# A depthwise convolution in 32 by 32 tiles of the array, its norm moved beside the second softmax, and output weights loaded and split in two halves

## Chip, cores and metric

The kernel runs on 1 core of one Trainium2 chip. The metric is the device time of one execution in microseconds (us). Lower is better. The time before the change is the median of 3 runs.

## What is computed

Two transformer-like blocks on 256 tokens of width 1024, all in float32. The first block is the one that the change touches. Its mixer, cut to what matters:

```python
h = rms_norm(x, norm_mix) * (1 + sc_a) + sh_a           # sc, sh, g: six parts of silu(c) @ w_ada + b_ada
conv_val, conv_gate, c_q, c_kv, k_rope = split(h @ w_in)
u  = conv_val * sigmoid(conv_gate)                      # 256 tokens x 512 channels
dw = depthwise_causal_conv(u, conv_w, width 31) + conv_b
y_conv = silu(layer_norm(dw, conv_ln_g, conv_ln_b))
y_attn = mla_attention(c_q, c_kv, k_rope, ...)          # 8 heads, 2 blocks of 128 queries, softmax
x = x + g_a * (concat(y_conv, y_attn) @ w_out)          # then a mixture of experts with sc_f, sh_f, g_f
```

After it come a mixture of 32 experts, and a second model of two layers with large dense products. None of that is changed.

## The kernel before, in words

Activations lie transposed, channels on the 128 partitions and the 256 tokens along the free axis; 512 channels are four groups of 128 (`KC` = 4). There is one hand-written program for each engine (`tensor_program` from L432, `scalar_program` L1117, `vector_program` L1550, `gpsimd_program` L2322, `sync_program` L406). The order of the work on each engine is the order written there, and engines meet at counting semaphores (`wait_ge`, `then_inc`). Nothing reorders it.

**Weights.** `weight_stream` (L124) lists all weight pieces of up to 1 MB in the order in which SyncE loads them, into a ring of four buffers `raw` (L410 to L424). A piece can be loaded when the piece four places ahead of it has been used up: a projection weight (`split`) when ScalarE has written its rounded half `w_hi` (L1130) and VectorE the rest `w_lo` (L1561), a piece of `w_ada` when TensorE has multiplied it. `w_ada` is 12 groups of two pieces. Groups 0 to 3 come first, groups 4 to 11 after the weights of the attention (L159), then the four pieces of `w_out` (L160). The `w_hi`, `w_lo` and `raw` buffers lie where the expert buffers `expert_w` lie later.

**Modulation.** `ada_group(g)` (L525) multiplies a column of silu(c), broadcast to 32 columns, with two pieces; its four products per piece write to four different groups of 32 output partitions (L532). ScalarE copies the result out (`copy_ada`, L1160, L1164), `ada_columns(g)` (L538, L541) turns it into columns, and `modulation_end` (L1611) adds the bias when all groups are there.

**Convolution.** `conv_taps` (L639) is a product on TensorE per tap and channel group: the 128 by 128 diagonal matrix of the tap's weights, times the 256 shifted tokens (L648), accumulated over 31 taps in banks 6 and 0. GpSimd builds each tap's four diagonals from the identity and the weights (`tap`, L2342, L2349) in a ring of two. Every fourth tap is followed by one ada group. `background(n)` puts n taps between the steps of the attention: after the sums for the key norms (L691), in the loop over pairs of heads (L704), between scores, softmax and transposes of either query block (L718, L729), and the rest at the end (L746).

**Attention.** Sums of squares (L676, L685), roots on VectorE and ScalarE (`token_roots`, L1569), then a loop over four pairs of heads: VectorE makes diagonals of the key roots (L1740), TensorE spreads them and rotates the queries (L699, L701), VectorE and GpSimd scale and rotate (L1746, L1749, L2372, L1754). Then for each of the two query blocks: scores (L714), mask and maximum on VectorE (L1763, L1767, L1772 to L1777), `Exp` on ScalarE (L1256), the division on VectorE (L1780, L1783), transposes on TensorE (L725), copies on ScalarE (L1269). Last the values (L738 to L742), copied and split by VectorE and ScalarE (L1788, L1151, L1608).

**Norm and output.** When all is done: the convolution's bias (L1797), the mean over channels (L752, L1801), the split of `w_out` (L1130, L1561), centring and squares (L1806, L1147), their sum on GpSimd (L2331), the first half of the output products (L435 to L437, called by `two_column_products` L466), `conv_norm` (L765; L502, L521), scaling with gain (L1812), `Silu` and split (L1286, L1151, L1608), and the second half. The rest of `w_out` follows, then the mixture.

Of the kernel before, what the change touches and what calls it, by code (L numbers as in the profile page):

```python
# [62 lines left out]
C_END = C_SEL + 1  # L63
# [26 lines left out]
VEC_C = [("conv_w", CONV_K * KC)]  # L90
# [33 lines left out]
def weight_stream():  # L124
# [34 lines left out]
    ada(range(4, 12))  # L159
    for j in range(4):  # L160
        columns(("out", j), "w_out", j * CW)
    for i in range(2):
# [15 lines left out]
def build(nc, a, consts, out):  # L178

    ctx = ExitStack()  # L180
    with ctx:
# [106 lines left out]
        tap_made, tap_used = signal("tap_made"), signal("tap_used")  # L288
# [33 lines left out]
        ring = [hid[:, n, :].rearrange("p (c m) -> p c m", c=KC) for n in range(2)]  # L322
        CONV_BANK = (6, 6, 0, 0)
# [82 lines left out]
        def sync_program(L):  # L406
            L.dma_start(x_tok, a["x"].rearrange("(t p) d -> p t d", p=P)).then_inc(
                x_in.sem, x_in.up("x", 16))
            for i, (_, _, k, width, _) in enumerate(entries):
# [4 lines left out]
                if i == E["ffn1_0", "unit", 2]:  # L414
                    L.wait_ge(moe.pe.sem, moe.pe.at(("down", N_PAIRS - 1)))
                if j >= 0 and entries[j][4]:
# [15 lines left out]
        def tensor_program(T_):  # L432
# [142 lines left out]
            for n, group in ((1, VEC_B), (2, VEC_C), (3, VEC_D)):  # L575
# [63 lines left out]
            def conv_taps():  # L639
                for k in range(CONV_K):  # L640
                    start = PAD - (CONV_K - 1) + k
                    if k == 0:
                        T_.wait_ge(attn.pool.sem, attn.pool.at("pad"))
                        T_.wait_ge(attn.dve.sem, attn.dve.at(("u", 1)))
                        T_.wait_ge(attn.act.sem, attn.act.at(("k", 3)))
                    T_.wait_ge(tap_made.sem, tap_made.at(k))
                    for c in range(KC):
                        last = T_.matmul(pair(CONV_BANK[c])[:, c % 2, :], ring[k % 2][:, c, :],  # L648
                                         u_pad[:, c, start:start + T],
                                         start=k == 0 and c % 2 == 0, stop=k == CONV_K - 1,  # L650
                                         skip_group_check=True)
                    last.then_inc(tap_used.sem, tap_used.up(k))
                    if k % 4 == 0:
                        g = 4 + k // 4
                        if g == 4:
                            T_.wait_ge(attn.dve.sem, attn.dve.at("k_sums"))
                        else:
                            ada_columns(g - 1)
                        ada_group(g, 5)
                    yield  # L660

            steps = conv_taps()

            def background(n):
                for _ in range(n):
                    next(steps, None)
# [15 lines left out]
            for t in range(TT):  # L682
                for h in range(HEADS):
                    c = t * HEADS + h
                    T_.matmul(bank[5][:, c:c + 1], k_sq[0:NOPE, h, t * P:(t + 1) * P],  # L685
                              ones[0:NOPE, 0:1], start=True, stop=True)
                c = TT * HEADS + t
                last = T_.matmul(bank[5][:, c:c + 1], k_rope_sq[:, t * P:(t + 1) * P],
                                 ones[0:ROPE, 0:1], start=True, stop=True)
            last.then_inc(attn.pe.sem, attn.pe.up("k_sums"))  # L690
            background(3)  # L691


            for j in range(HEADS // 2):
                b, b2 = (1, 2)[j % 2], (3, 4)[j % 2]
                T_.wait_ge(attn.dve.sem, attn.dve.at(("k_diag", j)))
                if j < 2:
                    T_.wait_ge(attn.act.sem, attn.act.at(f"v{j}"))
                T_.matmul(pair(b)[0:QK], ones[:, 0:QK], squares[:, 2 * j:2 * j + 2, :],  # L699
# [4 lines left out]
                background(1)  # L704


            T_.wait_ge(attn.dve.sem, attn.dve.at("scale"))
            for t in range(TT):
# [9 lines left out]
                background(6)  # L718
                T_.wait_ge(attn.dve.sem, attn.dve.at(("prob", t)))
                for kt in range(t + 1):  # L720
# [8 lines left out]
                    background(4)  # L729
# [3 lines left out]
            for j in range(HEADS // 2):  # L733
# [11 lines left out]
                background(1)  # L745
            background(CONV_K)  # L746
            ada_columns(11)
# [1828 lines left out]
```

## Time and profile before

| | us |
|---|---|
| median of 3 runs | 1612.41 |
| lowest, highest | 1611.44, 1616.75 |
| the profiled execution | 1617.86 |
| its span, first to last instruction | 1616.4 |
| mean granted TensorE clock | 0.951 |

The span is what the instructions cover; the execution's own time is 1.5 us longer, for what lies around it. All rows below are from this one execution. In rows of groups and of the timeline, PE is TensorE's matmul, PEld its weight load, DVE VectorE, ACT ScalarE, POOL GpSimd and SP SyncE. A float32 product appears as two matmul records, each with a weight load. A line gives engine, line of the kernel, operation, what is written and read, the shape, and the count. PEclk of 1.00 is 2.4 GHz, 0.50 is 1.2 GHz.

### The profile page before, as it was taken

Reading aid. Unit: us, or ns where it says so; the run is one execution under the profiler, and the core shown is the slowest. Engines: PE = TensorE matmul, PEld = TensorE weight load, DVE = VectorE, ACT = ScalarE, POOL = GpSimd, SP = SyncE. Lnnn points to the kernel's source line nnn. Section 1 sums busy time; section 2 is a strip of 40 time slices with the busy share of each in tenths; the row PEclk is TensorE's granted clock in tenths of the full one; section 3 lists DMA queues with packets and bytes.
Section 4 is the critical chain, followed back from the end, with each engine's and each line's share of the span. In section 5 each row is a group of like instructions: output and inputs, shape, how many; then the busy total and the mean of one; then the engine's idle time right before and its main releaser. Section 6 shows DMA issues by size and latency. Waiting matters only on the chain.

```text
span 1616.4 us, 21211 instructions
## 1 busy us (share of the span) xinstructions
PE 1476.8 (91%) x8602; PEld 1175.0 (73%) x8602; DVE 933.1 (58%) x1429; ACT 672.4 (42%) x973; POOL 125.6 (8%) x142
## 2 busy tenths in 40 slices
PE   5798987799999989999996699999799998999995
PEld 2775767444444448888896688888788888888885
DVE  2524234522322147886675778876678866788663
ACT  2430224121111136555535545555355555555542
POOL 1003311000000110000000010001010003100001
PEclk7888988899999999999999799999999999999997
DMA  7412535499999034555642145545435554355520
GB/s 287 195 52 104 203 119 224 186 411 421 421 420 411 2 157 169 196 195 194 256 157 78 39 169 191 196 174 204 157 128 199 189 197 188 120 199 190 196 110 27
DMA packets 45429, 312.38 MB, mean 193 GB/s; under 512 B 6995, under 2 KB 7124, under 8 KB 8468
## 3 DMA queue, kind: packets, MB, share of 16 engines
q1 hardware_dynamic: 42320, 305.02, 48.4%
q10 hardware_dynamic: 1476, 4.59, 0.7%
q0 software_dynamic: 1536, 1.42, 0.3%
q8 instruction: 68, 1.11, 0.3%
q14 instruction: 29, 0.24, 0.0%
HBM read 335.13 MB, written 1.05 MB: 208 GB/s over the span
## 4 chain that ended last, share of the span: by engine, by line
PE 72%; ACT 9%; DVE 9%; issue 8%; DMA 1%; POOL 1%; ACTq 0%; POOLq 0%; DVEq 0%
PE psum L462 21%; PE psum L463 11%; PE psum L845 9%; ACT w_hi L1130 5%; PE psum L881 4%; PE psum L435 4%; PE psum L436 3%; PE psum L437 3%; PE psum L648 3%; PE psum L821 2%; PE psum L894 2%; DVE w_lo L1561 2%; ACT hid L1370 2%; PE psum L532 1%; PE psum L1021 1%
## 5 line engine op out<-in xcount | busy, mean ns | idle before, releaser
L462 PE MATMUL psum<-a_both,w_hi 128*128 128x512 f32 x1408 | 497.8, 398 | 8.1 <-DVE a_both L1608 8.1
L1561 DVE TENSOR_TENSOR w_lo<-raw,w_hi 128x2048 fp32r<-128x2048 f32 x168 | 381.8, 2286 | 135.2 <-ACT w_hi L1130 135.2
L463 PE MATMUL psum<-a_both,w_lo 128*128 128x256 f32 x1408 | 395.7, 281 | 0.0
L1130 ACT ACTIVATE w_hi<-raw 128x2048 fp32r<-128x2048 f32 x168 | 316.6, 1900 | 47.7 <-PE psum L437 45.7
L462 PEld LDWEIGHTS psum<-a_both,w_hi 128*128 128x128 f32 x1408 | 265.3, 188 | 71.1 <-issue 9.1
L463 PEld LDWEIGHTS psum<-a_both,w_lo 128*128 128x128 f32 x1408 | 267.3, 190 | 0.1
L462 PE MATMUL psum<-h_all,w_hi 128*128 128x512 f32 x704 | 244.8, 391 | 2.1 <-DVE h_all L2062 2.1
L435 PE MATMUL psum<-a_both,w_hi 128*128 128x256 f32 (+1 forms) x560 | 167.6, 299 | 53.8 <-issue 20.8
L463 PE MATMUL psum<-h_all,w_lo 128*128 128x256 f32 x704 | 198.5, 282 | 0.0
L436 PE MATMUL psum<-a_both,w_hi 128*128 128x256 f32 (+1 forms) x560 | 165.5, 295 | 0.0
L437 PE MATMUL psum<-a_both,w_lo 128*128 128x256 f32 (+1 forms) x560 | 165.2, 295 | 0.0
L435 PEld LDWEIGHTS psum<-a_both,w_hi 128*128 128x128 f32 (+1 forms) x560 | 114.3, 204 | 56.9 <-issue 36.7
L462 PEld LDWEIGHTS psum<-h_all,w_hi 128*128 128x128 f32 x704 | 132.1, 188 | 30.4 <-DVE h_all L2062 2.7
L845 PE MATMUL psum<-expert_w,arena 128*64 128x512 f32 x640 | 140.8, 592 | 0.8 <-DVE arena L1977 0.8
L463 PEld LDWEIGHTS psum<-h_all,w_lo 128*128 128x128 f32 x704 | 133.1, 189 | 0.0
L2331 POOL TENSOR_TENSOR dense_squares<-dense_squares 128x256 f32<-128x256 f32 x63 | 51.7, 820 | 965.9 <-ACT dense_squares L1147 962.5
L1378 ACT ACTIVATE h_all<-hid 128x256 fp32r<-128x256 f32 x88 | 36.8, 419 | 194.3 <-DVE hid L2081 194.3
L436 PEld LDWEIGHTS psum<-a_both,w_hi 128*128 128x128 f32 (+1 forms) x560 | 114.1, 204 | 0.1
L437 PEld LDWEIGHTS psum<-a_both,w_lo 128*128 128x128 f32 (+1 forms) x560 | 114.1, 204 | 0.1
L845 PEld LDWEIGHTS psum<-expert_w,arena 128*64 128x64 f32 x640 | 45.9, 137 | 92.1 <-issue 90.8
L2008 DVE SCALAR_TENSOR_TENSOR h_lo<-psum,arena,h_hi 128x512 fp32r<-128x512 f32 x40 | 28.2, 746 | 90.3 <-ACT h_hi L1345 90.3
L881 PE MATMUL psum<-expert_w,arena 128*64 128x512 f32 x320 | 73.1, 598 | 1.9 <-ACT arena L1333 1.9
(336 smaller groups left out, 1670.7 us busy)
## 6 DMA issues: line engine op xcount, KB each, us to landing
raw<-in_stream SPq DMA_DIRECT2D x191, 1024.0 KB, 4.8
expert_w<-in_experts SPq DMA_DIRECT2D x96, 1024.0 KB, 12.2
arena<-in_bands ACTq DMA_DIRECT2D x1, 3840.0 KB, 13.2
arena<-in_x SPq DMA_DIRECT2D x1, 1024.0 KB, 6.0
out<-arena SPq DMA_DIRECT2D x2, 512.0 KB, 2.6
raw<-in_stream SPq DMA_DIRECT2D x1, 768.0 KB, 6.3
raw<-in_stream SPq DMA_DIRECT2D x1, 640.0 KB, 7.6
arena<-in_window_means POOLq DMA_DIRECT2D x1, 544.0 KB, 4.1
```

The lines of the kernel that those rows point to most:

```text
L435: T_.matmul(dst, wh, xh, start=first, stop=False, skip_group_check=not check)
L436: T_.matmul(dst, wh, xl, start=False, stop=False, skip_group_check=not check)
L437: return T_.matmul(dst, wl, xh, start=False, stop=last, skip_group_check=not check)
L462: T_.matmul(bank[b][:, :], wh, x, start=first, stop=False, skip_group_check=True)
L463: return T_.matmul(bank[b][:, 0:T], wl, x[:, 0:T], start=False, stop=last, skip_group_check=True)
L648: last = T_.matmul(pair(CONV_BANK[c])[:, c % 2, :], ring[k % 2][:, c, :], u_pad[:, c, start:start + T], start=k == 0 and c % 2 == 0, stop= ...
L845: last = T_.matmul(bank[0][n * SLOTS:(n + 1) * SLOTS, :], chosen[g % 2][:, k, c0 + n * SLOTS:c0 + (n + 1) * SLOTS], w[:, k, :], start=k == ...
L881: last = T_.matmul(bank[2 + half][n * SLOTS:(n + 1) * SLOTS, :], hidden_t[p % 2][:, k, n * SLOTS:(n + 1) * SLOTS], w[:, k, half * 512:(hal ...
L1130: S.activation(w_hi[n % N_SPLIT][:, 0:size], raw[i % N_RAW][:, 0:size], ACT.Copy).then_inc(hi_made.sem, hi_made.up(i))
L1378: S.activation(h_all[:, u, 0:T], h[:, 0, :], ACT.Copy).then_inc(st.act.sem, st.act.up(("hid_hi", u)))
L1561: V.tensor_tensor(w_lo[n][:, 0:size], raw[i % N_RAW][:, 0:size], w_hi[n][:, 0:size].bitcast(F32), ALU.subtract).then_inc(lo_made.sem, lo_m ...
L2331: G.tensor_tensor(sq[:, 0, :], sq[:, 0, :], sq[:, k, :], ALU.add).then_inc(st.pool.sem, st.pool.up((key, k)))
```

## The change

- The 128 by 128 diagonals go, and GpSimd's work on them. A new input `taps` (2 MB) holds for each channel group and tap a 32 by 32 diagonal for each of the four groups of 32 partitions. It is loaded by SyncE into buffers that the split weights do not need then, after the last use of the weight `gate23` and before the first piece of ada group 4.
- Each tap of each channel group is now four products of 32 rows by 32 columns (`conv_chunk`): row group r holds channels 32r to 32r+31, the column group is the tap's number modulo 4, and each row group writes to a bank of its own (0, 5, 6, 7). After a chunk of 31 taps, ScalarE copies the four banks out (`copy_parts`), four more products with stacked identities add the four column groups (`conv_sum`), and ScalarE copies the sum with the bias (`copy_conv`, before on VectorE).
- The chunks stand at fixed places: chunk 0 after the key sums, chunks 1 and 2 in the loop over pairs of heads, chunk 3 after the second block's scores.
- The sums for the key norms share bank 4 with those for the queries, and VectorE waits for both. Two diagonals of the key roots are made ahead of the loop, the others inside it.
- Ada groups 4 to 11 no longer run every fourth tap: 4 to 6 stand around the second softmax, 7 and 8 after the values, 9 to 11 after the norm's root.
- The norm: mean on TensorE before the second block's transposes, its copy on VectorE between maximum and division of the second block, centring, sums and scaling on GpSimd, squares on ScalarE before it copies the second block's transposes, the gain in the `Silu`'s scale.
- The pieces of `w_out` stand in the stream as two after ada group 7 and two after group 11; the first is split before the values are copied, the second after ada group 7, the last two after group 11. `conv_norm` between the halves of the output products goes.
- The constants get 32 more columns, and one of four small transposes and copies at the start goes (the tap weights).

```diff
+    for j, groups in ((0, range(4, 8)), (2, range(8, 12))):
+        ada(groups)
         columns(("out", j), "w_out", j * CW)
+        columns(("out", j + 1), "w_out", (j + 1) * CW)
...
+                if i == E["ada", 4, 0]:
+                    L.wait_ge(w_used.sem, w_used.at(E["gate23"]))
+                    L.dma_start(expert_w[by_slot[1]][:, SLOT:], a["taps"]).then_inc(
...
+            def conv_chunk(c):
+                if c == 0:
+                    T_.wait_ge(attn.pool.sem, attn.pool.at("pad"))
+                    T_.wait_ge(attn.dve.sem, attn.dve.at(("u", 1)))
+                    T_.wait_ge(attn.act.sem, attn.act.at(("k", 3)))
+                    T_.wait_ge(taps_in.sem, 16)
+                else:
+                    T_.wait_ge(attn.act.sem, attn.act.at(("conv", c - 1)))
                 for k in range(CONV_K):
                     start = PAD - (CONV_K - 1) + k
+                    out_at = slice(k % 4 * 32, k % 4 * 32 + 32)
+                    for r in range(4):
+                        at = slice(32 * r, 32 * r + 32)
+                        last = T_.matmul(pair(TAP_BANK[r])[out_at, 1, :], taps[at, c, k, :],
+                                         u_pad[at, c, start:start + T], start=k < 4,
+                                         stop=k + 4 >= CONV_K, skip_group_check=True)
+                last.then_inc(attn.pe.sem, attn.pe.up(("parts", c)))
+
+            def conv_sum(c):
+                T_.wait_ge(attn.act.sem, attn.act.at(("parts", c)))
+                for r in range(4):
+                    last = T_.matmul(pair(0)[32 * r:32 * r + 32, 0, :],
+                                     cst[:, C_STACK:C_STACK + 32], parts[:, c, r, :], start=True,
+                                     stop=True, skip_group_check=True)
+                last.then_inc(attn.pe.sem, attn.pe.up(("conv", c)))
...
-            background(3)
+            conv_chunk(0)
             for j in range(HEADS // 2):
...
+                else:
+                    T_.wait_ge(attn.dve.sem, attn.dve.at(("q_sin", j - 2)))
...
-                background(1)
+                if j % 2 == 0:
+                    conv_sum(j // 2)
+                else:
+                    conv_chunk(1 + j // 2)
...
+            scores(0)
+            conv_sum(2)
+            T_.wait_ge(attn.act.sem, attn.act.at(("conv", 2)))
+            next_ada(4)
+            turn_probabilities(0)
+            scores(1)
+            ada_columns(4)
+            conv_chunk(3)
+            conv_sum(3)
+            ada_group(5, 5)
+            next_ada(6)
+            T_.wait_ge(attn.act.sem, attn.act.at(("conv", 3)))
+            for c in range(KC):
+                last = T_.matmul(pair(6)[:, 0, :], ones[:, :], conv[:, c, :], start=c == 0,
+                                 stop=c == KC - 1)
+            last.then_inc(mix.pe.sem, mix.pe.up("mean"))
+            turn_probabilities(1)
...
+            next_ada(7)
+            T_.wait_ge(mix.pool.sem, mix.pool.at(("conv", KC - 1)))
...
+            next_ada(8)
+            spread_root(mix, "conv", 6)
+            for g in range(9, 12):
+                next_ada(g)
             ada_columns(11)
...
             T_.wait_ge(mix.dve.sem, mix.dve.at("mod"))
...
-            two_column_products(("out", 0), ("out", 1), 1, 2, wait_y, (4, 5, 6, 7, 0, 1, 2, 3),
-                                conv_norm)
+            two_column_products(("out", 0), ("out", 1), 1, 2, wait_y, (4, 5, 6, 7, 0, 1, 2, 3))
```

ScalarE's new order:

```diff
+            for c in range(2):
+                copy_parts(c)
+                copy_conv(c)
+            copy_parts(2)
...
+            copy_conv(2)
+            copy_ada(4, 5)
+            exponentials(0, s0)
+            copy_probabilities(0)
+            copy_parts(3)
+            exponentials(1, s1)
+            copy_conv(3)
+            copy_ada(5, 5)
+            copy_ada(6, 5)
+            for c in range(KC):
+                S.wait_ge(mix.pool.sem, mix.pool.at(("centred", c)))
+                S.activation(conv_squares[:, c, :], conv[:, c, :], ACT.Square).then_inc(
+                    mix.act.sem, mix.act.up(("conv", "sq", c)))
+            copy_probabilities(1)
+            splits(E["out", 0])
             for j in range(HEADS // 2):
                 S.wait_ge(attn.dve.sem, attn.dve.at(("y", j)))
                 hi(attn, "y_hi", KC + j, normed[:, KC + j, :])
+            copy_ada(7, 5)
+            splits(E["out", 1])
+            root(mix, "conv")
+            copy_ada(8, 5)
...
+            for g in range(9, 12):
+                copy_ada(g, 5)
+            splits(E["out", 3])
```

VectorE and GpSimd:

```diff
-            V.wait_ge(attn.pe.sem, attn.pe.at("q_sums"))
+            V.wait_ge(attn.pe.sem, attn.pe.at("k_sums"))
             token_roots(attn, "q", bank[4][:, 0:2 * HEADS], QK, roots16)
...
+                if t:
+                    V.wait_ge(mix.pe.sem, mix.pe.at("mean"))
+                    V.tensor_scalar(mean, pair(6)[:, 0, :], 1.0 / CONV_CH, None,
+                                    ALU.mult).then_inc(mix.dve.sem, mix.dve.up("mean"))
                 V.wait_ge(attn.act.sem, attn.act.at(("exp", t, HEADS - 1)))
...
             d = mix.dve
+            splits(E["out", 0])
+            sum_squares_start(mix, "conv", KC, 6)
+            splits(E["out", 1])
+            sum_squares_end(mix, "conv", 6)
             modulation_end(mix, 4, 8)
...
             for c in range(KC):
                 lo(mix, "y_lo", c, conv[:, c, :], "y_hi")
+            splits(E["out", 3])
...
+            G.wait_ge(mix.dve.sem, mix.dve.at("mean"))
+            for c in range(KC):
+                G.tensor_tensor(conv[:, c, :], conv[:, c, :], mean, ALU.subtract).then_inc(
+                    mix.pool.sem, mix.pool.up(("centred", c)))
...
+            G.wait_ge(mix.dve.sem, mix.dve.at(("conv", "rstd")))
+            for c in range(KC):
+                G.tensor_tensor(conv[:, c, :], conv[:, c, :], rstd, ALU.mult).then_inc(
+                    mix.pool.sem, mix.pool.up(("scaled", c)))
```

## Rows read from the trace of the kernel before

**Rows 1.** By stretch: length; busy of PE, PEld, DVE, ACT, POOL; clock; DMA share; GB/s.

```profile
118.00:123.00 5.00, 5.00 (x17) 2.87 (x20) 2.34 (x12) 0.22 (x1) 1.04 (x1) 0.50 0.00 0
151.50:225.00 73.50, 71.07 (x449) 55.77 (x447) 18.75 (x43) 16.22 (x46) 25.89 (x25) 1.00 0.45 172
252.20:256.40 4.20, 4.20 (x20) 4.20 (x21) 1.55 (x5) 3.23 (x7) 0.00 (x0) 0.50 0.00 0
```

**Rows 2.** Chain of waits from 118 to 225 us, shares by line.

```profile
by line: PE psum L648 48.0%; PE psum L532 14.7%; PE psum L699 5.5%; PE psum L714 5.3%; PE psum L541 5.1%; DVE arena L1754 5.0%; PE psum L701 4.6%; POOL arena L2372 3.6%; PE psum L725 2.6%; DVE arena L1740 1.3%; issue 1.0%; DVE a_both L1608 
```

**Rows 3.** TensorE's timeline: taps, ada products, values by half, scores, output products.

```profile
88.60 0.28 PE L437 MATMUL psum<-a_both,w_lo 128*128 128x256 f32 x1
117.94 3.78 PE L648 MATMUL psum<-arena,hid 128*128 128x256 f32 x8
141.61 1.10 PE L699 MATMUL psum<-arena,ones 128*96 128x512 f32 x2
155.17 2.05 PE L714 MATMUL psum<-arena 96*128 96x128 f32 x16 [2.43 <-DVE vec L1757]
161.40 1.92 PE L532 MATMUL psum<-raw,small 128*32 128x512 f32 x16
163.25 7.18 PE L648 MATMUL psum<-arena,hid 128*128 128x256 f32 x32
221.94 0.32 PE L738 MATMUL psum<-arena 128*64 128x128 f32 x1
222.04 0.27 PE L740 MATMUL psum<-arena 128*64 128x128 f32 x1
224.39 0.38 PE L742 MATMUL psum<-arena 128*64 128x128 f32 x2
238.22 0.55 PE L435 MATMUL psum<-a_both,w_hi 128*128 128x256 f32 x1 [3.07 <-DVE w_lo L1561]
246.00 0.28 PE L437 MATMUL psum<-a_both,w_lo 128*128 128x256 f32 x1
252.05 0.58 PE L435 MATMUL psum<-a_both,w_hi 128*128 128x256 f32 x1 [2.56 <-DVE a_both L1608]
271.26 0.28 PE L437 MATMUL psum<-a_both,w_lo 128*128 128x256 f32 x1
```

**Rows 4.** ScalarE, VectorE and GpSimd: timeline of the softmax, splits and norm.

```profile
142.36 1.28 ACT L1256 ACT_TABLE_LOAD   x1
164.34 2.44 DVE L1783 TENSOR_SCALAR arena<-arena,small 128x128 f32<-128x128 f32 x8
223.75 0.43 DVE L1608 TENSOR_TENSOR a_both<-normed,a_both 128x256 fp32r<-128x256 f32 x1 [0.48 <-ACT a_both L1151]
227.47 0.43 DVE L1608 TENSOR_TENSOR a_both<-normed,a_both 128x256 fp32r<-128x256 f32 x1 [0.48 <-ACT a_both L1151]
227.35 7.29 ACT L1130 ACTIVATE w_hi<-raw 128x2048 fp32r<-128x2048 f32 x4
233.48 8.89 DVE L1561 TENSOR_TENSOR w_lo<-raw,w_hi 128x2048 fp32r<-128x2048 f32 x4
242.74 1.43 ACT L1147 ACTIVATE arena<-hid 128x256 f32<-128x256 f32 x4 [8.10 <-DVE hid L1806]
243.65 2.49 POOL L2331 TENSOR_TENSOR arena<-arena 128x256 f32<-128x256 f32 x3 [17.85 <-ACT arena L1147]
```

**Rows 5.** Groups from 118 to 225 us: count, busy us, mean ns, idle before.

```profile
L648 PE MATMUL psum<-arena,hid 128*128 128x256 f32 x248 | 58.4, 389 | 0.0
L1256 ACT ACTIVATE arena<-arena,small,vec 128x256 f32<-128x256 f32 x8 | 4.7, 588 | 6.5 <-DVE small L1777 6.5
L1256 ACT ACTIVATE arena<-arena,small,vec 128x128 f32<-128x128 f32 x8 | 3.8, 479 | 16.5 <-DVE small L1777 16.5
```

**Rows 6.** DMA issues in the same stretch: count, KB each, median us to landing.

```profile
raw<-in_stream SPq DMA_DIRECT2D x16, 1024.0 KB, 6.2
```

**Rows 7.** GB/s in 40 slices from 258 to 300 us, while the experts' weights load.

```profile
GB/s 16 0 78 195 398 429 429 437 414 429 445 406 437 429 437 414 429 414 406 437 414 421 414 429 429 414 406 445 406 414 453 273 39 0 0 0 0 0 0 0
```

More of the change, by code:

```diff
@@ L321, in build @@
         k_sq = wide[:, 0:HEADS * T].rearrange("p (h t) -> p h t", h=HEADS)
-        ring = [hid[:, n, :].rearrange("p (c m) -> p c m", c=KC) for n in range(2)]
-        CONV_BANK = (6, 6, 0, 0)
+        TAP_BANK = (0, 5, 6, 7)
+        by_slot = {(first_split + s) % N_SPLIT: s for s in range(4)}
+        taps = expert_w[by_slot[1]][:, SLOT:].rearrange("p (c k m) -> p c k m", c=KC, m=32)
+        parts = expert_w[by_slot[0]][:, SLOT:].rearrange("p (c r t) -> p c r t", c=KC, r=4)
+        conv_squares = dense_squares[:, KC:2 * KC, :]
         kr = mean[0:QK, :]
@@ L574, in tensor_program @@
             T_.wait_ge(head.dve.sem, head.dve.at("angle"))
-            for n, group in ((1, VEC_B), (2, VEC_C), (3, VEC_D)):
+            for n, group in ((1, VEC_B), (3, VEC_D)):
                 r = sum(count for _, count in group)
@@ L640, in conv_taps @@
                 for k in range(CONV_K):
                     start = PAD - (CONV_K - 1) + k
[L642 to L666, printed above, removed]
+                    out_at = slice(k % 4 * 32, k % 4 * 32 + 32)
@@ L703, in tensor_program, with scores @@
                     attn.pe.sem, attn.pe.up(("q_turned", j)))
[L704 to L708 removed]
+                if j % 2 == 0:
+                    conv_sum(j // 2)
+                else:
+                    conv_chunk(1 + j // 2)
+            def scores(t):
                 keys = (t + 1) * P
@@ L744, in tensor_program @@
                 last.then_inc(attn.pe.sem, attn.pe.up(("y", j)))
-                background(1)
-            background(CONV_K)
-            ada_columns(11)
-            T_.wait_ge(mix.dve.sem, mix.dve.at(("conv", KC - 1)))
-            for c in range(KC):
-                last = T_.matmul(pair(5)[:, 0, :], ones[:, :], conv[:, c, :], start=c == 0,
-                                 stop=c == KC - 1)
-            last.then_inc(mix.pe.sem, mix.pe.up("mean"))
+            next_ada(7)
+            T_.wait_ge(mix.pool.sem, mix.pool.at(("conv", KC - 1)))
+            for t in range(TT):
+                last = T_.matmul(bank[6][:, t:t + 1], conv_squares[:, 0, t * P:(t + 1) * P],
+                                 ones[:, 0:1], start=True, stop=True)
+            last.then_inc(mix.pe.sem, mix.pe.up(("conv", "sum")))
+            next_ada(8)
+            spread_root(mix, "conv", 6)
+            for g in range(9, 12):
+                next_ada(g)
+            ada_columns(11)
             T_.wait_ge(mix.dve.sem, mix.dve.at("mod"))
@@ L1675, in vector_program @@
             V.wait_ge(head.pe.sem, head.pe.at("vec_bcd"))
-            for n, group in ((1, VEC_B), (2, VEC_C), (3, VEC_D)):
+            for n, group in ((1, VEC_B), (3, VEC_D)):
                 r = sum(count for _, count in group)
@@ L1732, in vector_program, with key_diagonals @@
             token_roots(attn, "k", sums_k, QK, roots_k)
-            for j in range(HEADS // 2):
-                b, b2 = (1, 2)[j % 2], (3, 4)[j % 2]
-                V.wait_ge(d.sem, d.n)
+            def key_diagonals(j):
+                V.wait_ge(d.sem, d.at(("k", "roots")))
                 V.wait_ge(attn.pe.sem, attn.pe.at(("ckv", "sum")))
@@ L2505, in band_rows, with tap_rows @@
     return bands.reshape(P, 2 * KR * 3 * P)
+def tap_rows(inputs):
+    import numpy as np
+    w = np.asarray(inputs["conv_w"])[0]
+    taps = np.zeros((P, KC, CONV_K + 1, 32), np.float32)
+    for p in range(P):
+        taps[p, :, 0:CONV_K, p % 32] = w[:, p::P].T
+    return taps.reshape(P, KC * (CONV_K + 1) * 32)
 def window_means():
```

145 lines of the change are left out of this document (49 added, 96 removed).

## The prediction

> **What bounds the kernel now.** I read the times by stretch first, to see which stage the edits touch and whether an engine fills it. From 151.5 to 225 us TensorE is busy 71.07 of 73.5 us at full clock, while VectorE has 18.75 and ScalarE 16.22 [rows 1]. The stage is bound by TensorE. The chain of waits over 118 to 225 us says by what: 48.0% of those 107 us, or 51 us, are the tap products of L648, and 14.7% the ada products [rows 2]. So the attention does not wait for its own steps; it waits for convolution taps put between them. The timeline then gives prices: 32 tap records (four taps) take 7.18 us, 0.22 us a record [rows 3], and the groups count 248 records [rows 5], 31 taps times four channel groups times two passes. What follows the stage is serial too: the first output product starts at 238.22 us, the first half of the first two column blocks ends at 246.28, the second starts only at 252.05, behind the norm, and the last output product ends at 271.54 [rows 3]. I take 118.0 us (first tap) and 271.5 us as the ends of what changes.
>
> **One chunk of the new convolution.** A channel group has 31 taps times four row groups, 124 products or 248 records of 256 columns, 992 records in all, four times today's. Whether that is a gain hangs on how many of the 16 tiles of 32 by 32 run together. The trace shows four column groups together: an ada group is 16 records of 512 columns, each twice a tap record, 0.44 us, so 7.0 us one after the other; it takes 1.92 us [rows 3]. A waiting second pass does not hold back another column group either: of the products of the values, the second half's first record (L738, 221.94) starts before the first half's (L740, 222.04), which is earlier in the program [rows 3]. Four row groups together no row shows. The bounds: with all 16 tiles, the fullest has 8 taps times two passes, 16 x 0.22 = 3.5 us, with fill 3.7; with column groups alone, 248 x 0.22 / 4 = 13.6 us, as much as today. I take 3.7, nearest to the ada row, since independence of tiles is what that row shows, and keep both ends.
>
> The Trainium skill (TensorE: Matmul & The Clock Gate, Part 3, Measured speedup vs the span model) gives 10.6 times for 16 such tiles, not 16. By it, 992 x 0.22 = 218 us become 20.6, or 5.1 us a chunk, and the sum below would be 5.8 us smaller.
>
> **The path after the change, step by step.** To 118.0 us nothing moves. SyncE's new wait for `gate23` ends at 88.9 us [rows 3]; behind it stand the taps (2 MB) and ada pieces that today load earlier. The 2 MB land within some 9 us (6.2 for a piece of 1 MB [rows 6], 2.5 more for the second at the 420 GB/s of [rows 7]), 20 us before chunk 0 needs them, and ada group 4 is first used near 143. Cost nothing; its cover is 20 us. The shared bank makes VectorE start the query roots after the key sums; that is under chunk 0. The larger constants and the missing small transpose lie before 40 us and are taken at nothing, from a loss of 0.5 us to a gain of 0.5.
>
> 1. Chunk 0 starts at 118.0. The clock there is 0.50 until 123 [rows 1], where 5 us do the work of 2.5: it ends at 124.6.
> 2. Four pairs of spread and rotation, each 512 columns in two passes: 4 x 0.22 = 0.9 us, 1.10 with its tail [rows 3]; eight are 7 us; chunks 1 and 2, 7.4; two `conv_sum` of 0.5 (half of one ada group's piece). Sum 15.4, less 0.2 of overlap: chunk 2 ends at 139.8. Today VectorE's last step keeps TensorE waiting 2.43 us here [rows 3]; now it lies under chunk 2's 3.7. ScalarE's copies (1.43 for four [rows 4]) lie under the next pair. Scores start at 139.8, not 155.2: **15.4 us gained**.
> 3. First softmax. A new queue: ScalarE must copy the third sum and ada group 4 before the exponentials. Scores 2.05, sum and its copy 0.9, ada 1.9, copy 0.6 (an estimate, 512 columns where 256 take 0.36 [rows 4]), table load 1.28 [rows 3, 4]: 146.7. Exponentials 3.8, division 2.44 [rows 4, 5], transposes 0.9 (2.6% of the chain's 107 us for three sets [rows 2]), first copy and handovers 1.0: 154.9. Second scores, twice as many keys, are 4.1 at full clock; TensorE has idled 8 us before, so I take 5.0: 160.
> 4. ada columns 0.8 (5.1% of the chain for seven groups [rows 2]), chunk 3 with some slow clock 4.0: 165. ScalarE copies its parts (1.5) ahead of the second exponentials (4.7 [rows 5]); behind these stand copies of sum and ada 5: 172.4. That wait costs at most the 5 us of columns and chunk, since VectorE's maximum runs meanwhile.
> 5. A second new wait: VectorE's division of the second block stands behind the mean, which stands behind ada columns 0.8, ada 6 1.9 and its product 2.5 on TensorE: 178. Division 2.4, transposes 2 x 0.9. On ScalarE the squares (1.43) wait for GpSimd's centring (four at 0.83 [rows 4]), and four copies of the transposes wait for the squares: 183.9. Values, 2.8 (221.94 to 224.77 [rows 3]): first pair ready at 184.8, but ScalarE first splits `w_out`'s first piece, 1.9 [rows 4]. Copy and split of the values, 1.24 a pair (223.75 to 227.47 is three [rows 4]), end at 190.4.
> 6. VectorE: first `w_lo` 2.3, roots with ScalarE's second split (1.9) and a table load ahead of them, diagonals, second `w_lo` 2.3: 197.3.
> 7. **Late next: the loads.** Piece 1 of ada 9 goes into the buffer of `w_out`'s second piece, so SyncE holds it and all behind it until 197.3. Five pieces follow (ada 9.1 to 11.1): about 5.0 for the first (the 6.2 of [rows 6] is a median over pairs, whose second waits 2.5), and 4 x 2.5: 212.3. Last products, copy, columns, route: 5.0. Output products start at 217.3, not 238.2: **20.9 gained**. GpSimd's scaling, `Silu` and splits of the convolution end before, near 200.
> 8. Output products take 33.3 us today. The hole for the norm goes, 252.05 - 246.28 = 5.8, and the second slow stretch, 4.2 us at 0.50 [rows 1], costs 2.1 less. 25.4 remain: end at 242.7, not 271.5. **28.8 gained in all.**
>
> After that nothing changes: the experts' loads hang on the same output products as before and keep their distance to their use.
>
> The profiled execution took 1617.86 us, 5.4 above the median, and I subtract from either: 1589.1 of its own time, 1583.6 as a median.
>
> **Rivals.**
> - **Passes in pairs**, chance 0.12. If the second pass of a product holds back the next row group of its own column group, each product costs one pass: 124 x 0.22 / 4 = 6.8 us a chunk. Four times 3.1 more: 16.4 gained, 1596.0. For it: both passes of a tile stand side by side in the program; no row has two row groups. Against it: the ada row, where this does no harm across columns.
> - **Row groups one after the other: slower**, chance 0.12. Then a chunk is 13.6, four times 9.9 more, all four on the path since the attention waits for each: 39.6 - 28.8 = 10.8 lost, 1623.2. This is also the case in which the change doesn't do what it says. It decides from 3.7 + 28.8 / 4 = 10.9 us a chunk.
> - **Strict program order**, chance 0.03. If a matmul could not start before the one ahead of it, all second passes would block: 124 x 0.22 = 27.3 a chunk, 94 more, 65.6 lost, 1678. The value rows speak against it [rows 3]. The Trainium skill (same page, Part 3, The mechanism) says that matmuls keep strict program order; by that the time would be this one, and the trace of before does not agree, 221.94 standing ahead of 222.04.
> - **Hidden anyway**, chance 0.04: chunks near 10 us, or waits of steps 3 to 5 that grow with the slow clock until nothing is left; 1612.
>
> **How the numbers follow.** The forecast has 0.65. Its own range: with full clock everywhere in steps 3 to 5 some 6 us more are gained, 1577; with 1.2 GHz through scores, chunk 3, mean and values some 9 us less, 1593. The remaining 0.04 is a stage shorter still, if the last loads overlap better than in step 7: under 1576. The whole range, 1576 to 1603, takes in the forecast and the pairs, and leaves out about 0.2. A measurement of this kernel tells 0.3%, 4.8 us, from no change. Faster: 0.65 + 0.12 + 0.04 = 0.81; same 0.04; slower 0.15.
>
> **What would show it.** In the profile after: about 992 records on the chunk's line, or slightly fewer if some are missing, with chunks of some 3.7 us (6.8, 13.6 or 27 for the rivals); the second block's scores near 155, four chunks done near 165; ScalarE idle before the second exponentials until the parts of chunk 3 are copied; VectorE waiting for the mean ahead of the division; SyncE's wait for the second `w_lo` and 420 GB/s behind it; the output products in one piece from near 217. Wrong would be: chunks over 10 us, first output product after 238, or loads that land long before their use, so that not they but a wait of steps 3 to 6 sets the start.

## The result, and the profile after

The changed kernel takes 1607.13 us (median of 20 runs, 1599.4 to 1611.91), the kernel before 1616.63 beside it (20 runs, 1610.81 to 1621.39): a ratio of 0.9941, 95% interval 0.9926 to 0.9955, or 9.5 us faster. The forecast was 1583.6 with a range from 1576 to 1603. The sign was right; of the 28.8 us forecast a third came. The forecast was reckoned from a median of three runs (1612.41); twenty give 4.2 us more, which shifts its level, not the gain.

The profiled execution took 1607.0 us, 10.9 less than the 1617.86 of before. The last output product ended at 271.54 us [rows 3]; now it ends at 260.41, 11.1 sooner. So the whole difference lies in the stage that the prediction walked through, and its steps can be checked one by one. Most of it came at the end: 8.0 of the 11.1 us lie in the output products themselves (7.9 forecast), and only 3.2 ahead of them (20.9 forecast). TensorE's timeline of the changed kernel (start, length, line, what is written and read, count, in brackets the idle time before):

```profile
117.66 7.69 PE L662 MATMUL psum<-arena,expert_w 32*32 32x256 f32 x248
...
129.63 3.64 PE L662 MATMUL psum<-arena,expert_w 32*32 32x256 f32 x171
133.87 1.97 PE L662 MATMUL psum<-arena,expert_w 32*32 32x256 f32 x77 [0.60 <-issue]
...
140.11 5.58 PE L662 MATMUL psum<-arena,expert_w 32*32 32x256 f32 x248
145.62 2.05 PE L730 MATMUL psum<-arena 96*128 96x128 f32 x16
...
158.64 1.97 PE L742 MATMUL psum<-cst,arena 128*128 128x128 f32 x8 [7.88 <-DVE arena L1840]
...
160.44 5.78 PE L730 MATMUL psum<-arena 96*128 96x256 f32 x16
...
166.94 4.67 PE L662 MATMUL psum<-arena,expert_w 32*32 32x256 f32 x226
171.87 0.69 PE L662 MATMUL psum<-arena,expert_w 32*32 32x256 f32 x22 [0.27 <-issue]
...
180.41 2.42 PE L541 MATMUL psum<-raw,small 128*32 128x512 f32 x16
182.76 3.15 PE L761 MATMUL psum<-hid,ones 128*128 128x256 f32 x8
...
191.56 3.68 PE L742 MATMUL psum<-cst,arena 128*128 128x128 f32 x16 [5.65 <-DVE arena L1840]
...
224.44 3.64 PE L541 MATMUL psum<-raw,small 128*32 128x512 f32 x16
228.79 1.87 PE L550 MATMUL psum<-cst,ada_rows 128*128 128x1 f32 x8 [0.72 <-ACT ada_rows L1196]
230.94 3.63 PE L798 MATMUL psum<-w_route,mod 128*128 128x36 f32 x16 [0.28 <-DVE mod L1661]
235.07 0.58 PE L444 MATMUL psum<-a_both,w_hi 128*128 128x256 f32 x1
...
260.13 0.28 PE L446 MATMUL psum<-a_both,w_lo 128*128 128x256 f32 x1
```

Four chunks (L662) of 248 records stand where 248 records of L648 stood [rows 5]: 25.1 us of TensorE's time in place of 58.4. A chunk takes 7.69, 6.21, 5.58 and 5.62 us from its first record to its last, where 3.7 was forecast. The scores start at 145.62 (155.17 before), the output products at 235.07 (238.22 before) and without a hole: 25.3 us to their end, where 33.3 were needed before.

Stretches of it by clock (length; busy PE, PEld, DVE, ACT, POOL; clock; DMA share; GB/s), of the changed kernel:

```profile
118.00:123.00 5.00, 5.00 (x168) 3.77 (x138) 4.07 (x21) 0.41 (x2) 0.00 (x0) 0.50 0.02 3
123.70:154.40 30.70, 25.73 (x647) 13.47 (x616) 13.23 (x28) 8.60 (x24) 5.10 (x4) 1.00 0.12 42
154.40:164.60 10.20, 5.96 (x18) 4.92 (x19) 2.95 (x12) 3.45 (x12) 0.00 (x0) 0.50 0.21 88
...
200.00:235.00 35.00, 28.64 (x145) 14.43 (x144) 11.70 (x22) 17.18 (x23) 3.43 (x5) 0.63 0.77 310
```

Before, TensorE was busy 71.07 of 73.5 us at 1.00 [rows 1]. Now it idles for whole microseconds in the softmax, and in or behind its longest waits (3.12, 5.65 and 7.88 us) the granted clock goes down to 0.50. Between 200 and 235 us its mean is 0.63, and the products that take 1.92 us at full clock take 3.64 (the row at 224.44).

The two new waits of steps 4 and 5 stand in the timelines of ScalarE, VectorE and GpSimd of the changed kernel:

```profile
172.69 1.21 ACT L1271 ACTIVATE expert_w<-psum 128x256 f32<-128x256 f32 x4 [11.45 <-PE psum L662]
173.76 0.62 ACT L1290 ACTIVATE arena<-arena,small,vec 128x256 f32<-128x256 f32 x1
...
185.94 0.42 DVE L1834 TENSOR_SCALAR stat<-psum 128x256 f32<-128x256 f32 x1 [16.20 <-PE psum L761]
...
186.51 4.99 DVE L1840 TENSOR_SCALAR arena<-arena,small 128x256 f32<-128x256 f32 x8
...
186.45 2.92 POOL L2392 TENSOR_TENSOR hid<-hid,stat 128x256 f32<-128x256 f32 x4 [44.90 <-DVE stat L1834]
189.51 0.85 POOL L2397 TENSOR_TENSOR dense_squares<-dense_squares 128x256 f32<-128x256 f32 x1
```

ScalarE waits 11.45 us for chunk 3 ahead of the second exponentials, VectorE 16.20 for the mean ahead of the division, as forecast. Not forecast: the division takes 4.99 us and runs beside GpSimd's centring (L2392) and the first of its sums (L2397).

### The profile page after: what moved, and what is told of

It is laid out like the page before. It is cut to its first block, busy times and chain, and to the rows that moved or that the text cites. A ratio compares the mean times of both kernels' runs of the same rounds, so it can differ in the third digit from the quotient of the medians.

```text
span 1605.4 us, 22743 instructions
## 1 busy us (share of the span) xinstructions
PE 1459.1 (91%) x9377; PEld 1146.4 (71%) x9377; DVE 924.3 (58%) x1416; ACT 680.1 (42%) x993; POOL 99.2 (6%) x119
## 4 chain that ended last, share of the span: by engine, by line
PE 85%; DVE 6%; ACT 4%; DMA 2%; issue 1%; POOL 1%; ACTq 0%; POOLq 0%; DVEq 0%; SPq 0%
PE psum L471 31%; PE psum L472 16%; PE psum L877 9%; PE psum L913 4%; PE psum L444 4%; PE psum L446 3%; PE psum L445 3%; PE psum L926 2%; PE psum L853 2%; DVE w_lo L1608 1%; PE psum L662 1%; DMA raw<-in_stream 1%; PE psum L1053 1%; PE psum L541 1%; ACT w_hi L1162 1%
```

## Experiments

The runs of each set ran on one chip with the kernel before beside them (1615.26, 1616.46 and 1616.07 us as medians). Ratios are to it; the change itself has 0.9941.

### What limits a chunk

Three columns of tiles in place of four, 12 tiles:

```diff
-out_at = slice(k % 4 * 32, k % 4 * 32 + 32)
+out_at = slice(k % 3 * 32, k % 3 * 32 + 32)
...
```

> Each tap's four products go to three column groups in turn (tap modulo 3) instead of four, so 12 tiles of 32 by 32 work at once; sums and copies cover 96 partitions. In the changed kernel a round of 16 tiles, which is 64 instructions (load and product, two passes each), repeats every 0.65 us, not every 0.43. Theory A, TensorE has only about that many instructions under way, so a round can't start before the one ahead of it is through: a round of 48 instructions fits, repeats every 0.43 us, and a chunk takes 11 x 0.43 + 0.2 = 4.9 us at full clock instead of 5.6; the four chunks give 2 to 3 us back. Theory B, the array itself or its reads serve only some 10 tiles at once: 11 rounds keep 0.5 us or more, a chunk takes 5.6 to 6. Theory C, a fixed cost of 22 ns for each record: 248 records, 5.6 us as now.

Measured: 1607.68 us (6 runs), ratio 0.9947 [0.9927, 0.9967]. The chunk at full clock (it starts at 139.47) takes 5.84 us, 0.26 more than with 16 tiles. A limit of the tiles themselves, of the moved columns in each, would have cost a third more, 7.4 (an estimate, 5.58 x 4 / 3); so it is not the number of tiles at work that limits. Theory A (a limit of instructions under way) expected 4.9 us and falls; theories B and C are left.

The four columns of one tap group ordered ahead of the rows:

```diff
-for k in range(CONV_K):
-    for r in range(4):
+for k, r in ((k0 + n, r) for k0 in range(0, CONV_K, 4) for r in range(4)
+             for n in range(4) if k0 + n < CONV_K):
...
```

> The same products with the column group changing fastest and the row group slowest inside each round of four taps. Theory A (a limit of instructions under way) and theory C (a fixed cost for each record) expect no difference: 5.6 us a chunk at full clock, rounds of 0.65 us. Rival D, products to one column group queue behind each other: now four column groups in a row are free, and a chunk falls to 3.7 to 4.5 us, some 5 us in all.

Measured in a single run: 1608.93 us; chunks 7.42, 6.65, 5.85 and 5.6 us. The order makes no difference, so no queue of a column group holds a round back.

Four taps of 31:

```diff
-for k in range(CONV_K):
+for k in range(4):
...
```

> Leaves out 27 of the 31 taps of each chunk, so the convolution is not computed; all waits and the order stay. A chunk is then one round, 0.9 us instead of 5.6 (7.7 for the first, at the slow clock). Theory P, all four chunks lie on the path with their full length: 6.8 + 5.3 + 4.7 + 4.7 = 21 us gone at the start of the second exponentials, and most of it at the first output product. Rival H, other engines' chains take over: VectorE's rotation in the loop over head pairs (some 4 us a pair) and the loads behind; then less than 12 us. My prediction's price of 3.7 for a chunk would have been worth 7 to 8 us of it under P.

Measured: 1598.53 us (4 runs), ratio 0.9884 [0.9855, 0.9913]. A chunk of 32 records, in this kernel's timeline:

```profile
129.20 0.71 PE L662 MATMUL psum<-arena,expert_w 32*32 32x256 f32 x32
...
224.19 0.58 PE L444 MATMUL psum<-a_both,w_hi 128*128 128x256 f32 x1
```

216 more records cost 5.58 - 0.71 = 4.87 us, 22.5 ns each. That is the price in a long row: a record itself lasts some 0.4 us here, so the 32 records of this short chunk all start within about 0.3 us, some 10 ns apart. The second reading is as useful: 21.8 us of chunks went (25.1 to 3.3), but the first scores start only 9.0 us sooner, and the output products 10.9, at 224.19. Without the taps VectorE becomes the wait: TensorE waits 3.44 and 1.76 us for it ahead of the first scores, and ScalarE 0.72 us ahead of the second exponentials. So chunks that cost what I forecast would not have brought the forecast start of 217.3 either.

Each product cut into two of 128 columns: the same columns, twice the records.

```diff
-last = T_.matmul(..., u_pad[at, c, start:start + T], ...)
+for t in range(TT):
+    last = T_.matmul(..., u_pad[at, c, start + t * P:start + (t + 1) * P], ...)
...
```

> Every product of the convolution is cut into two of 128 columns, so that a chunk has 496 records in place of 248 and moves the same columns. Theory B (what a round of 16 tiles can move sets its 0.65 us): a chunk stays at 5.4 to 6.0 us at the full clock and the run at 1607. Theory C (each record costs 22.6 ns of a common supply, whatever its columns): 496 x 22.6 ns = 11.2 us a chunk at the full clock; the scores of block 0 start some 11 us later than 145.6 us and the run is 10 to 17 us slower than with the change.

Measured: 1634.08 us (2 runs), ratio 1.0116 [1.0092, 1.0141]. Chunk 1 at full clock, in this kernel's timeline:

```profile
136.71 3.47 PE L663 MATMUL psum<-arena,expert_w 32*32 32x128 f32 x179
140.85 2.69 PE L663 MATMUL psum<-arena,expert_w 32*32 32x128 f32 x128 [0.67 <-issue]
144.31 2.69 PE L663 MATMUL psum<-arena,expert_w 32*32 32x128 f32 x128 [0.77 <-issue]
147.76 1.44 PE L663 MATMUL psum<-arena,expert_w 32*32 32x128 f32 x61 [0.77 <-issue]
```

12.5 us, 496 records. Half the columns do not make a record cheaper (2.69 / 128 = 21.0 ns): theory C holds and theory B falls. Each record brings a weight load of its own, and no run tells which of the two the price is for. The run is slower by more than the 10 to 17 us expected: the first scores start 21.6 us later (167.20), not 11, since three chunks stand ahead of them, and since at full clock, after every 128 records, 0.67 to 1.31 us more go as "issue", in which TensorE waits for nothing that the profile shows. The trace offers a candidate for these gaps. The DMA view of the changed kernel from 110 to 146 us, with no load under way:

```profile
GB/s 0 0 0 0 0 0 0 0 0 0 18 0 0 0 0 18 0 0 0 0 0 0 0 18 0 0 0 18 0 0 0 0 0 0 18 0 0 0 18 0
...
q8 instruction: 6, 0.10, 1.2%
```

Six packets of some 16 KB. In these 36 us TensorE carried out 815 records and as many weight loads, 6.4 times 256 instructions; in the run with half columns it is four packets from 136 to 150 us, for 500 records and 499 weight loads. The Trainium skill (Runtime: NRT & Kernel Launch, Instruction fetch mechanics) says that an engine's instructions come in blocks of 16 KiB, 256 instructions, and that crossing from one to the next is mostly hidden. A block is then 128 matmul records with their weight loads: the 128 of these rows. If the gaps are these blocks, they are not hidden for products this short. That is argued from the count and the size alone: the packets land 1.2 to 1.9 us ahead of the gaps, not in them, and no run tests it.

### What the new waits cost

VectorE's mean behind the second division:

```diff
-if t: V.wait_ge(mix.pe.sem, mix.pe.at("mean")); V.tensor_scalar(mean, ...)
 V.wait_ge(attn.act.sem, attn.act.at(("exp", t, HEADS - 1)))
 V.reciprocal(total, total)
 ...
+if t: V.wait_ge(mix.pe.sem, mix.pe.at("mean")); V.tensor_scalar(mean, ...)
```

> VectorE copies the mean after the second block's division instead of ahead of it. In the changed kernel the exponentials end at 178.5 us, but the division waits until 186.3 and then takes 4.99 us beside GpSimd's centring. Theory W, this wait is on the path and the centring slows the division: the division starts near 179 and takes 2.2 us, the transposes start right behind the mean, near 186 instead of 191.6, ScalarE's copies are then held by the squares (near 190) and the values start 3 to 4 us earlier than 195.9; the first output product comes 3 to 4 us before 235.1. Rival L, the late loads set the output's start whatever comes before them: values earlier, first output product within 1 us of 235.

Measured: 1603.5 us (5 runs), ratio 0.9918 [0.989, 0.9947], 3.6 us under the change; the two intervals overlap, so the time alone does not show the gain. In the trace the output products start at 231.03, 4.0 us sooner. The division, the transposes, their copies and the first output product in this kernel's timelines:

```profile
178.33 2.19 DVE L1836 TENSOR_SCALAR arena<-arena,small 128x256 f32<-128x256 f32 x8
...
185.26 1.91 PE L742 MATMUL psum<-cst,arena 128*128 128x128 f32 x16
...
189.10 2.04 ACT L1304 ACTIVATE arena<-psum 128x512 f32<-128x512 f32 x4
...
231.03 0.58 PE L444 MATMUL psum<-a_both,w_hi 128*128 128x256 f32 x1
```

The division starts 8.2 us sooner, right behind the exponentials, and takes 2.19 us in place of 4.99. In the changed kernel six of its eight operations take 0.81 us, each beside one operation of GpSimd (four of the centring, two of the sums), and the two that fall between take 0.34 (the one at 189.44, between 189.37 and 189.51, and the one at 190.43). The Trainium skill (SBUF — State Buffer, SBUF: two separate sides) says that VectorE, in its two-port mode or with two SBUF inputs, and GpSimd share a pair of ports that one holds for a whole instruction while the other blocks. The trace agrees, one operation of VectorE for one of GpSimd; which mode the division runs in, no run here shows.

Not all of the 8.2 us comes through. TensorE's transposes still stand behind ada 6 and the mean in program order and start 6.3 us sooner (185.26). ScalarE's copies of them stand behind the squares, which wait for the centring, and start 3.6 us sooner (189.10, not 192.71).

### What the clock costs

Twelve unread products of 256 columns (the expectation counts one too many) in the waits of ada groups 8 to 11; the diff shows those ahead of the halves:

```diff
+def fill():
+    T_.matmul(pair(0)[:, 1, :], ident, stat[:, 4, :], start=True, stop=True)
 ...
 for half in range(2):
+    if g >= 8: fill()
     T_.wait_ge(raw_in[i % N_RAW].sem, raw_in[i % N_RAW].at(i))
```

> Products of 256 columns that nobody reads are put ahead of each wait for the last four ada groups and their columns (13 in all, 0.43 us each at the full clock), so that TensorE idles less from 202 to 225 us; the landings stay. Theory K (the lower clock lengthens the path behind the last landing): the granted clock is 1.0 in most of 206 to 235, the last group, its columns and the router's term take 5 us behind the landing in place of 9.8, the first output product starts at 230 to 231.5 in place of 235.1, the output products run at the full clock from their start, and the run is 4 to 6 us faster than with the change, near 1602. Rival L (the landings alone set the tail): under 1 us. Rival: the extra products make TensorE late at a clock that stays at 0.5: 3 to 6 us slower.

Measured: 1603.0 us (4 runs), ratio 0.9917 [0.9897, 0.9936], 4.1 us under the change, with intervals that just overlap. From 206 to 235 us, first the change, then this kernel:

```profile
206.00:235.00 29.00, 25.07 (x116) 12.47 (x116) 8.10 (x16) 12.46 (x17) 3.43 (x5) 0.56 0.80 326
```

```profile
206.00:235.00 29.00, 25.42 (x145) 12.28 (x144) 7.67 (x17) 12.30 (x18) 3.44 (x5) 0.88 0.87 356
```

The last half of ada group 11 and the first output product in this kernel's timeline:

```profile
228.96 1.06 PE L547 MATMUL psum<-raw,small 128*32 128x512 f32 x8 [0.80 <-DMA raw<-in_stream]
...
234.31 0.38 PE L444 MATMUL psum<-a_both,w_hi 128*128 128x256 f32 x1
```

That half landed at 228.91, and the first output product started 5.4 us behind it, in place of 9.8 (225.3 and 235.07 in the change). So theory K holds for the path behind the last landing: 4.4 us there. Two things did not come as expected. The first output product is only 0.8 us sooner, since the landing came 3.6 us later: 2.1 us of that lay ahead of the first added product (the second transposes start at 193.70, not 191.56), and the rest is open. And the output products did not keep the full clock: it is 0.50 again from 235 to 237. The profiled execution, the slowest of the four, took 1606.96 us, no less than the change's 1607.0; that the run as a whole gains 4 us is likely, not shown.

### What sets the late start

VectorE's mean behind the division as above, the second exponentials ahead of chunk 3's copies, ada 5 and 6 in TensorE's idle time ahead of chunk 3, the second transposes and ada 7 behind it, and both output weights split ahead of the values:

```diff
 next_ada(4)
+next_ada(5)
 turn_probabilities(0)
 scores(1)
-ada_columns(4)
+next_ada(6)
+ada_columns(6)
 conv_chunk(3)
 conv_sum(3)
-ada_group(5, 5)
-next_ada(6)
+turn_probabilities(1)
+ada_group(7, 5)
...
```

> With VectorE's mean behind the division; the second block's exponentials ahead of chunk 3's copies on ScalarE; ada groups 5 and 6 in TensorE's idle time ahead of chunk 3 and group 7 right behind it; the second block's transposes ahead of the mean; the first two output weights split as soon as ScalarE is through with the transposed probabilities, on VectorE ahead of the values' copies. Theory W (the end of the stage is set by a chain: second w_lo, then seven loads of 2.5 us each in order, then group 11): the last ada half lands by 205 us in place of 225.3, the first output product starts between 205 and 213 in place of 235.1, and the run is 20 to 28 us faster than with the change, 1580 to 1587. Rival P (TensorE's own work at the lower clock, 28.6 us between 200 and 235, sets it): the first output product not before 222 and the run above 1594. Chunks stay at 5.6 us in both.

Measured: 1598.56 us (6 runs), ratio 0.9893 [0.9873, 0.9914]: 8.6 us under the change, not 20 to 28, and the first output product at 228.55, where neither theory had it. The last ada half landed at 217.7, 7.6 us sooner and not 20. Rows of this kernel's timeline say why:

```profile
177.31 2.33 PE L662 MATMUL psum<-arena,expert_w 32*32 32x256 f32 x70 [2.33 <-issue]
...
199.53 1.01 PE L786 MATMUL psum<-ones,dense_squares 128*128 128x1 f32 x4 [6.11 <-POOL dense_squares L2398]
200.48 3.64 PE L541 MATMUL psum<-raw,small 128*32 128x512 f32 x16
...
228.55 0.58 PE L444 MATMUL psum<-a_both,w_hi 128*128 128x256 f32 x1
```

Chunk 3 loses 2.33 us to "issue", right behind a stretch of loads (402 GB/s from its start to the gap, 42 in the gap); TensorE waits 6.11 us for the norm's sums with ada 8, landed at 194.3, behind them; and from 200 us on an ada group with columns and copy costs some 6.15 us, the clock being 0.50 from 195.7 to 223.0. Loads are bound to the groups' use, so TensorE's order paces them.

So in the next run ada 7 goes ahead of chunk 3 in a bank of its own, the splits between the second exponentials and chunk 3's copies, ada 8 behind the second transposes and ada 9 ahead of the sums:

```diff
+T_.wait_ge(attn.dve.sem, attn.dve.at(("negative", 1)))
+ada_group(7, 4)
 conv_chunk(3)
 conv_sum(3)
+ada_columns(7)
 turn_probabilities(1)
-ada_group(7, 5)
+ada_group(8, 5)
...
```

> As the run before it (loads sooner), with ada group 7 ahead of chunk 3 in a bank of its own, both output weights split between the second block's exponentials and chunk 3's copies (ScalarE idled there 4.6 us), group 8 right behind the second block's transposes and group 9 behind the values, ahead of the norm's sums (TensorE idled there 6.1 us). Theory W (a chain of splits, loads and groups set the late start): the last ada half lands by 200 us in place of 222.6, the first output product starts between 200 and 211 in place of 228.6, and the run takes 1574 to 1584. Rival P (ada groups on TensorE at the lower clock, 6.15 us each, pace the tail whatever the loads do): start at 214 to 222 and 1586 to 1594. Rival G (loads that run beside chunk 3 hold back TensorE's instructions): chunk 3 takes 8 us or more in place of 5.6, as the 2.33 us of issue time in it in the run before.

Measured: 1588.92 us (5 runs, 1584.87 to 1594.82), ratio 0.9851 [0.9829, 0.9872]. This version beats both, clear of noise: some 27 us under the kernel before, 18 under the change. Its timeline:

```profile
169.91 3.39 PE L662 MATMUL psum<-arena,expert_w 32*32 32x256 f32 x161
175.77 2.05 PE L662 MATMUL psum<-arena,expert_w 32*32 32x256 f32 x87 [2.47 <-issue]
...
207.53 1.05 PE L550 MATMUL psum<-cst,ada_rows 128*128 128x1 f32 x8 [2.92 <-ACT ada_rows L1199]
...
213.00 0.58 PE L444 MATMUL psum<-a_both,w_hi 128*128 128x256 f32 x1
```

The last ada half landed at 200.3 (217.7 in the run before; the 222.6 of the expectation is an output weight's) and the first output product starts at 213.0, 22.1 us sooner than in the change; the profiled execution, the fastest of the five, is 22.1 us shorter (1584.87). The start lies between the two theories' bounds, the median in rival P's. But TensorE does not pace the tail: it is busy 17.43 of the 23 us from 190 to 213, at a mean clock of 0.84. The loads came when theory W says, within 0.3 us, and what then ends the wait is new: ScalarE copies ada 11 only behind its `Silu` work (2.92 us idle at 207.53), and the router's term runs at 0.50 again (3.63 us). What rival G says fits too: chunk 3 takes 7.9 us beside loads, just short of the 8 expected (stretch, busy time, clock, DMA share and GB/s of the gap, in this kernel):

```profile
173.30:175.77 2.47, 0.00 (x1) 0.00 (x0) 2.47 (x6) 2.47 (x2) 0.00 (x0) 1.00 1.02 421
```

The same kernel with unread products from group 9 on, and four ahead of the norm's sums:

```diff
+if g >= 9: fill()
...
```

> The run beside it with unread products of 256 columns ahead of the halves and columns of groups 9 to 11 and four ahead of the norm's sums. Theory K (the lower clock): granted clock 1.0 from some 190 us on, first output product 3 to 5 us sooner than beside it, run 3 to 5 us faster. Rival: TensorE was late for nothing there, the same within 1 us.

Measured: 1587.27 us (5 runs), ratio 0.9822 [0.9805, 0.9839]. The clock from 190 to 213 us is 0.97 (0.84 beside it), but the medians are 1.7 us apart, not 3 to 5, and the intervals overlap: not decided. In the profiled execution (1592.17 us, the slowest of five) the first output product came at 218.40, later and not sooner; it was 6.6 us late at the mean, ahead of the first added product, and took 25.9 us from there to the first output product, where the run beside it took 27.0. With ScalarE's copy as the last wait there may have been less for the clock to give.

## Why the prediction was right or wrong

The mechanism was right in outline: tiles of all four row groups run together (248 records in 5.58 us, where one after the other takes 54.6 and four column groups alone 13.6), the taps on the path shrink from 58.4 to 25.1 us, and the new waits stand in the order and places named. The sizes were off, by 17.8 us at the start of the output products (235.07, not 217.3), and so the time came out above the range:

- **Step 1 and 2, the chunk's price: the first step that failed, 7.1 us.** I took "16 x 0.22 = 3.5 us, with fill 3.7" from the fullest tile. What limits a long row is a price for each record with its weight load: 248 x 22.5 ns = 5.6 (three columns, four taps, half columns). Four chunks took 25.1 us, not 18.0; the scores start at 145.62, not 139.8. The bound of 13.6 was rightly kept, but the nearest row, an ada group, has 16 records of 512 columns in 1.92 us, 120 ns each, and cannot show a price per record of 22 ns.
- **Passes in pairs and program order.** Neither is what happens: 5.6, not 6.8 or 27.3, and half columns cost as much. The 10.6 times of the Trainium skill (TensorE: Matmul & The Clock Gate, Part 3, Measured speedup vs the span model) came nearer than my 3.7: one after the other, 218 us became 22.4 at 5.6 a chunk, 9.7 times. That is a nearer number, not a reason for it: half columns show a price that the number of tiles does not give.
- **Steps 3 and 4.** Scores to scores took 14.8 us, forecast 15.1. The second scores took 5.8, not 5.0, as the clock was 0.50 until 164.6. ScalarE waited as forecast; its copies ended at 179.4, forecast 172.4.
- **Step 5, the second step that failed: 3.8 us from the mean to the values' splits.** The wait for the mean was named; that the division released by it would run beside GpSimd's centring, released by the same mean, was not: 4.99 us, not 2.4. The transposes took 3.68, not 1.8, at 0.50. The values' splits end at 202.16, 11.8 late.
- **Steps 6 and 7, the third: 4.8 us behind the last landing.** From the values' splits to the second `w_lo` 7.4 us, forecast 6.9, and to the last landing 15.8, forecast 15.0: the chain of loads was right. Behind it I took 5.0 us, the full clock's price; it took 9.8 (5.4 with TensorE kept busy). I had seen the low clock in the rows of before, and in the sum I charged it to scores and chunks only.
- **Step 8.** 25.3 us, forecast 25.4.

Together 7.1 + 3.8 + 4.8 = 15.7 of 17.8 us; some 2 are left in the second scores, the mean and the loads. The sum takes the terms as independent, and the run with four taps says that they are not: of 21.8 us taken from the chunks half came through. How much of the 7.1 would have come back, no run shows.

The range's end at 1593 for a slow clock had the right size by luck. Of the 9 us forecast, the stretches that it names (scores, chunk 3, mean and values) cost 2.0 (0.8 in the second scores, 1.2 in the mean); 1.9 in the transposes and 4.8 in the tail, which it does not name, make up the rest. And it stood beside the chunk's price as if only one of them would fail.

## What to carry to other kernels

Price a long row of short products by the record (here 22 ns, at 256 and at 128 columns) as well as by the tile, and look for issue gaps in it. Where a change empties a full engine, price what stands behind each new wait at the lower clock. When work is taken off an engine, look next at which loads its order holds back: moving the ada groups, the splits and the mean to where the new gaps are gave 18 us more, twice the change itself.

## What the runs showed of the hardware

- In a row of more than 100, a matmul record of a 32 by 32 tile with its weight load costs 21 to 22.5 ns at 256 and at 128 columns alike, at full clock. At 0.50 it is some 30 ns (168 records in the 5.00 us from 118), not twice as much: chunk 0, at 0.50 for most of its time, took 7.69 us and not twice 5.58.
- Instructions come in packets over DMA, here one of some 16 KB for each 250 to 270 instructions of TensorE (1,630 with six packets, 999 with four). In a row of short products a gap in their issue is 0.16 to 1.31 us with idle DMA. In the three runs with loads beside chunk 3 it is 2.33 to 2.49 us: twice with 416 and 421 GB/s in the gap, once with 402 ahead of it and 42 in it. No run took the loads alone away, so their part is argued, not shown.
- VectorE's eight divisions took 2.19 us alone. Beside GpSimd's `tensor_tensor` each that ran beside one took 0.81 us in place of some 0.3, and the eight took 4.99.
